# One decoder layer on one Trainium2 core: first-tile expert rows weighed after the next dots, gates and queries cut in halves, another end order

## The chip, the cores and the metric

One core of one Trainium2 chip runs the whole program. The engines are PE (TensorE matmul; PEld is its weight load), DVE (VectorE), ACT (ScalarE), POOL (GpSimd, here the issuer of gathers) and SP (SyncE, which issues most other transfers). The metric is the device time of one execution in microseconds (us); the time of a kernel is the median of its runs. Everything is 32-bit float, and each matmul of the program stands twice in the profile (two passes).

## What is computed

512 tokens, width 1024, one layer with three residual sub-layers and a final norm. The last sub-layer picks 128 expert rows for each token (8 heads, 16 each) from two tables in HBM of 16384 rows.

```python
hn = rms_norm(h, g_mix)          # 1: attention (3 branches) + chunked gMLP, merged by two gates
mg = sigmoid(merge_raw)
y = mg[0] * (o_nsa @ w_nsa_out) + mg[1] * (o_gmlp @ w_gmlp_out)
h = h + y @ w_mix_out
h = h + memory_cross_attention(rms_norm(h, g_xattn), rms_norm(mem, g_mem), w_xq, w_xkv, w_xo)
hn = rms_norm(h, g_peer)         # 3: experts
half_s, half_i = top_k(q @ sub_keys, 16)            # two halves of 128 keys
best_s, pos = top_k(half_s[0][:, None] + half_s[1][None, :], 16)
gate = softmax(best_s)
a = gelu(einsum('btd,bted->bte', hn, peer_u[expert]))
h = h + einsum('bte,bted->btd', gate * a, peer_v[expert])
return rms_norm(h, g_final)
```

## The kernel before

**Tiles and stages.** A tile is 128 tokens. Stage one takes tile 0 through sub-layers 1 and 2 (list FIRST). Stage two has 64 groups G: each gathers two rows of both tables for every token of tile 0 and adds them into h, and *beside* it tiles 1 to 3 go through sub-layers 1 and 2 (list SECOND). Stage three has 96 groups g of four rows for tiles 1 to 3; nothing else is left to be done there but the last heads' projections.

**The order beside.** It is worked out before the build. `memory_part` and the others write lists of items: `("mg", ch, c)` is a pair of merge gates (two products of 8 matmuls over 384 columns, with one sigmoid each), `("att", ch, i)` one attention head (scores, softmax, transposes, output), `("y", ...)`, `("mix", ...)` the merge and its output projection, `("norm", "x1", i)` the norm ahead of the cross-attention (its step i computes the row sums of tile i+1 on ACT, scales tile i on DVE, and turns tile i-1: PE transposes, ACT and DVE copy one half each), `("xq", ...)` and `("xa", ...)` the cross-attention's queries and heads, `("q1"/"s1"/"t1", ...)` the first picks of stage three. `spread` merges two lists by a table of costs, and `interleaved` (line 244) deals SECOND out to four places in each of the first 62 groups, by another table. ch is 0 for tile 0 and 1 for tiles 1 to 3. Every engine runs its own part of the items in this one order, and a stuck item holds back all behind it on that engine.

**One group of stage two on DVE** (line 1703): weigh the rows of the group before (`weigh0`, line 1675: expert weight = gelu times gate; it waits for ACT's gelu of that group), then dot, place 0, add a row, place 1, dot, add a row (`add_row0`, line 1686), place 2, once in eight groups the picks of the next head (`topk0`, some 35 instructions), place 3. ACT does places 0 and 1, waits for both dots, takes the gelu (line 1334), then place 2, once in eight groups the exponentials of the next head's picks (`soft`, line 1283), place 3. At the end of `topk` DVE waits for these and makes the gates. PE runs the items, and the next head's projection and scores.

**Gathers.** POOL issues one indirect gather of 128 rows (512 KB) for each expert of each table, in order. A gather of the first table waits for the dots of three groups earlier, one of the second, in stage two, for the adds of two groups earlier (two buffers), in stage three for PE's matmuls of three groups earlier.

**Stage three.** DVE takes four dots, weighs them (`weigh1`), and in the first group of each head picks the next head (`topk1`). ACT takes the gelu and makes four diagonal matrices; PE multiplies them with the gathered rows of the second table and sums over a tile in PSUM (`mix1`, line 1122). The last group of the last tile is left to DVE: it adds the PSUM sum to h (`add_out1`, line 1729), then the four rows one by one (line 1762); then comes the final norm.

**SP's queue.** Weight panels of 1 MB (`panel_turns`), each loaded when the last user of its place is done; x of tiles 1 to 3 is loaded again, over the gates of the first four channels, once all of y is there (line 639).

## Time and profile before

| | us |
|---|---|
| median of 3 runs | 2042.19 (2036.84 to 2042.98) |
| the profiled execution, its own time | 2044.01 |
| its span in the trace | 2042.2 |
| PE busy | 1713.9 (84%) |
| DVE busy | 1228.6 (60%) |
| POOL busy | 1027.5 (50%) |
| ACT busy | 554.5 (27%) |
| bytes read from HBM | 653.5 MB, 321 GB/s over the span |

The span is the time between the first and the last instruction of the trace; 1.8 us lie around it. The clock of PE that the chip granted has two levels in this trace, 1.2 GHz (0.50) and 2.4 GHz (1.00); its mean was 0.90. A busy share alone says little here, since the three stages have different limits.

### The profile page before, as it was taken

To read this page: it belongs to the slowest core of one execution; us is meant where nothing else is said; L and a number is where in the kernel's file an instruction comes from. 1 tells how busy PE (TensorE), PEld (TensorE's weight loads), DVE (VectorE), ACT (ScalarE), POOL (GpSimd) and SP (SyncE) were. 2 spreads that over 40 slices of the span, in tenths; PEclk is the share of its full clock that TensorE was granted. 3 is DMA by queue.
4 is the path that set the end of the run, shared out by engine and by line. 5 is a ranking of instruction groups with operands and counts; after the bars stand their busy time and mean duration, and the time that the engine had idled before them with its cause. 6 is when DMAs were issued, how large, how long until landed. Compare 5 with 4: busy or idle time off the path is not lost.

```text
span 2042.2 us, 18934 instructions
## 1 busy us (share of the span) xinstructions
PE 1713.9 (84%) x6032; PEld 1038.7 (51%) x6032; DVE 1228.6 (60%) x3103; ACT 554.5 (27%) x1245; POOL 1027.5 (50%) x1072
## 2 busy tenths in 40 slices
PE   7999988989889999687769899877777778777776
PEld 7988867766565657455434444333333333333322
DVE  1123137496775765755876666667666766676664
ACT  2262211043554312330312222222222222222221
POOL 0000023444332334432577777577777777777773
PEclk9799999789696999898879999999999989888998
DMA  9445558877564668765699999999999999999995
GB/s 382 164 158 214 182 193 317 309 272 287 199 232 145 213 243 330 266 214 190 229 362 420 420 420 420 417 415 418 418 420 420 420 419 416 419 419 420 420 419 227
DMA packets 165842, 656.89 MB, mean 322 GB/s; under 512 B 18672, under 2 KB 18928, under 8 KB 152944
## 3 DMA queue, kind: packets, MB, share of 16 engines
q0 software_dynamic: 147456, 536.94, 67.5%
q1 hardware_dynamic: 17136, 109.31, 13.8%
q10 hardware_dynamic: 1152, 9.44, 1.2%
q8 instruction: 49, 0.80, 0.1%
q14 instruction: 49, 0.40, 0.0%
HBM read 653.51 MB, written 2.10 MB: 321 GB/s over the span
## 4 chain that ended last, share of the span: by engine, by line
DMA 14%; POOL 12%; PE 11%; DVE 8%; issue 5%; ACT 1%; DVEq 0%; ACTq 0%; SPq 0%; POOLq 0%
PE bank L1122 9%; DMA V<-peer_v_dram,row_no 8%; POOL U L700 6%; DMA U<-peer_u_dram,row_no 6%; POOL V L700 5%; DVE U L1666 4%; PE bank L1072 2%; DMA pw<-peer_w_dram 0%; DVE hot L1642 0%; DVE hot L1644 0%; DVE sel L1646 0%; DVE h L1762 0%; ACT L1145 0%; DVE h L1686 0%; DVE hi L1618 0%
## 5 line engine op out<-in xcount | busy, mean ns | idle before, releaser
L1122 PE MATMUL bank<-V,diag 128*128 128x512 f32 x1520 | 736.1, 641 | 177.9 <-DMA V<-peer_v_dram,row_no 175.5
L700 POOL DMA_INDIRECT V<-peer_v_dram,row_no x512 | 509.5, 995 | 528.3 <-DVE h L1686 390.8
L1122 PEld LDWEIGHTS bank<-V,diag 128*128 128x128 f32 x1520 | 303.5, 204 | 598.3 <-issue 360.3
L700 POOL DMA_INDIRECT U<-peer_u_dram,row_no x512 | 506.1, 989 | 169.6 <-issue 130.1
L1666 DVE CUSTOM_DVE_ANT_0 U<-U,bank 128x1024 f32<-128x1024 f32 x384 | 445.6, 1216 | 194.6 <-DMA U<-peer_u_dram,row_no 194.5
L793 PE MATMUL bank<-hnT,W 128*128 128x128 f32 (+1 forms) x960 | 229.1, 401 | 6.2 <-DMA W<-w_panels_dram 5.4
L793 PEld LDWEIGHTS bank<-hnT,W 128*128 128x128 f32 x960 | 155.0, 204 | 73.5 <-issue 17.9
L1686 DVE SCALAR_TENSOR_TENSOR h<-V,wgt,h 128x1024 f32<-128x1024 f32 x128 | 163.9, 1281 | 2.7 <-DMA V<-peer_v_dram,row_no 2.5
L1666 DVE CUSTOM_DVE_ANT_0 U<-U,hp 128x1024 f32<-128x1024 f32 x128 | 155.8, 1218 | 10.2 <-DMA U<-peer_u_dram,row_no 10.1
L1311 ACT ACTIVATE diag<-ident,wgt 128x128 f32<-128x128 f32 x380 | 121.3, 389 | 102.0 <-PE bank L1122 91.2
L705 POOL COPY row_no<-eidx 128x16 uint32<-128x16 uint32 x32 | 7.6, 238 | 270.8 <-DVE eidx L1649 270.7
L1357 ACT ACTIVATE gel<-dot 128x4 f32<-128x4 f32 x96 | 19.6, 205 | 445.5 <-DVE dot L1666 445.5
L1671 DVE TENSOR_TENSOR wgt<-gel,gate 128x4 f32<-128x4 f32 (+1 forms) x160 | 26.1, 163 | 161.8 <-ACT gel L1357 103.5
L1072 PE MATMUL bank<-hnX,pw 128*128 128x384 f32 x256 | 92.6, 518 | 18.2 <-DMA pw<-peer_w_dram 15.8
L1072 PEld LDWEIGHTS bank<-hnX,pw 128*128 128x128 f32 x256 | 51.4, 203 | 59.2 <-DMA pw<-peer_w_dram 17.9
L1334 ACT ACTIVATE gel<-dot 128x2 f32<-128x2 f32 x64 | 13.0, 203 | 216.2 <-DVE dot L1666 215.9
L927 PEld LDWEIGHTS bank<-vsw,pt 128*128 128x128 f32 x320 | 50.5, 231 | 40.6 <-issue 39.2
L803 PE MATMUL bank<-W,yT 128*128 128x256 f32 x256 | 58.7, 392 | 5.9 <-DMA W<-w_panels_dram 5.1
L927 PE MATMUL bank<-vsw,pt 128*128 128x64 f32 x320 | 59.2, 327 | 4.6 <-issue 2.3
L793 PE MATMUL bank<-hnX,W 128*128 128x128 f32 (+1 forms) x256 | 59.0, 389 | 1.7 <-ACT hnX L1166 0.8
L1495 DVE CUSTOM_DVE_ANT_0 sm<-bank,causal 128x128 f32<-128x128 f32 (+3 forms) x64 | 31.0, 486 | 44.3 <-PE bank L917 44.2
L803 PEld LDWEIGHTS bank<-W,yT 128*128 128x128 f32 x256 | 50.2, 197 | 13.8 <-issue 5.7
(207 smaller groups left out, 1933.5 us busy)
## 6 DMA issues: line engine op xcount, KB each, us to landing
W<-w_panels_dram SPq DMA_DIRECT2D x84, 1024.0 KB, 7.0
pw<-peer_w_dram SPq DMA_DIRECT2D x8, 1152.0 KB, 8.3
pw<-peer_w_dram ACTq DMA_DIRECT2D x8, 1152.0 KB, 8.1
U<-peer_u_dram,row_no POOLq DMA_INDIRECT x512, 8.0
V<-peer_v_dram,row_no POOLq DMA_INDIRECT x512, 7.9
h<-x_dram SPq DMA_DIRECT2D x7, 512.0 KB, 9.7
gain<-gains_dram SPq DMA_DIRECT2D x7, 512.0 KB, 11.2
out_dram<-hp SPq DMA_DIRECT2D x4, 512.0 KB, 6.3
```

The costliest lines, as they stand in the source:

```text
L700: pool.indirect_dma_start(dst, None, table, bass.IndirectOffsetOnAxis(ap=row_no[:, slot, e:e + 1], axis=0)).then_inc(signal, 16)
L793: mm = pe.matmul(dst, w(k), act(k), start=(k == 0), stop=(k == k_tiles - 1))
L803: mm = pe.matmul(dst[:, n * 256:(n + 1) * 256], act(k), w[:, k, :], start=(k == 0), stop=(k == KD - 1))
L927: mm = pe.matmul(dst[:, 0:DK], pt[ch][:, (u - u0) % 3, kb * P:(kb + 1) * P], vsw[:, kb, br - 1, g * DK:(g + 1) * DK], start=(kb == 0), sto ...
L1072: mm = pe.matmul(bank[:, PROJ1, 0:N1 * P], pw[:, k, p * P:(p + 1) * P], hnX[1][:, k, :], start=(k == 0), stop=(k == KD - 1))
L1122: mm = pe.matmul(bank[:, OUT1[i] + n, :], diag1[:, g % 2, j, :], V1[g % VG][:, j, n * 512:(n + 1) * 512], start=(k == 0 and j == 0), stop= ...
L1311: ins = act.activation(diag[:, slot, j, :], ident[:], ACT.Copy, scale=wgt[:, e0 + j:e0 + j + 1])
L1357: act.activation(gel[:, k * GE:(k + 1) * GE], dot[:, k * GE:(k + 1) * GE], ACT.Gelu)\
L1495: free(dve.tensor_tensor_reduce(out=sm[ch][:, i % 3, 0:w], in0=src[:, 0:w], in1=causal[:, (3 - t) * P:(3 - t) * P + w], scale=1.0, scalar= ...
L1666: ins = dve.tensor_tensor_reduce(out=u_rows[j], in0=u_rows[j], in1=act_rows, scale=1.0, scalar=0.0, op0=ALU.mult, op1=ALU.add, accum_out=d ...
L1671: dve.tensor_tensor(wgt[:, es], gel[:, es], gate[:, slot, es], ALU.mult).then_inc(signal, 1)
L1686: dve.scalar_tensor_tensor(out=h[:, 0, :], in0=V0[:, G % VG0, j, :], scalar=wgt[:, e:e + 1], in1=h[:, 0, :], op0=ALU.mult, op1=ALU.add).th ...
```

## The change

Five edits.

1. **Weigh and add behind the next dots.** In a group of stage two DVE now takes dot, place 0, dot, place 1, and only then weighs the rows of the group before and adds them, with place 2 between the two adds.
2. **The picks' softmax one group later.** `topk` no longer waits for ACT. A new `topk_gate` does, one group on, in stage two behind the dots, in stage three behind `weigh1`; ACT's `soft` moves with it.
3. **Gates in halves.** A `("mg", ...)` item is one of the two products with its sigmoid, for tile 0 and for tiles 1 to 3, with half the cost; the table of costs deals everything out anew.
4. **Queries inside the norm.** The first two channels of the cross-attention's queries of tiles 1 to 3 are made in two parts, 256 columns (tiles 1 and 2) ahead of the last step of the norm, 128 behind it (`query_part`). x of tiles 1 to 3 is loaded again ahead of the first `mix` panel, when four of y's channels are done.
5. **The end.** DVE adds the four rows first and the PSUM sum after them; ACT takes a square root of a constant ahead of the last norm.

ACT loads a function table 182 times in the new order, 170 times in the old one (ten of the twelve for the sigmoids of the gates).

```diff
+    if n > 1:
+        out = out[:-1] + [("xqa", ch, 0), ("xqa", ch, 1)] + out[-1:]
...
-    out += spread(attention(0), spread([("mg", 0, c) for c in range(KD)], fill, cost), cost)
+    out += spread(attention(0), spread([("mg", 0, c, g) for c in range(KD) for g in range(2)], fill, cost), cost)
...
-    cost = {"att": 2, "ot": 1, "c": 5, "ks": 5, "kw": 5, "vsw": 4, "mg": 10}
-    out = out[:at] + spread(out[at:] + att, [("mg", 1, c) for c in range(EARLY_GATES)], cost)
+    cost = {"att": 2, "ot": 1, "c": 5, "ks": 5, "kw": 5, "vsw": 4, "mg": 5}
+    out = out[:at] + spread(out[at:] + att, [("mg", 1, c, g) for c in range(EARLY_GATES) for g in range(2)], cost)
...
-                if name == ("xq", 1, 0):
-
-                    sp.wait_ge(y_ready, 2 * KD)
+                if name == ("mix", 1, 0):
+
+                    sp.wait_ge(y_ready, KD + 4)
                     for t in range(1, NT):
                         tile(t)
+                if name == ("xq", 1, 0):
+
+                    sp.wait_ge(y_ready, 2 * KD)
                     gain(2)
                     gain(3)
...
+            def query_part(ch, c, lo, hi):
+                name = ("xq", ch, c)
+                if lo == 0:
+                    begin(name)
+                dst = bank[:, bank_of[name][0], lo:hi]
+                pan = panels_of(name)[0]
+                has_panel(pe, pan)
+                w = panel(pan, KD, 256)
+                for k in range(KD):
+                    mm = pe.matmul(dst, w[:, k, c % 2 * P:(c % 2 + 1) * P], hnX[ch][:, k, lo:hi],
+                                   start=(k == 0), stop=(k == KD - 1))
+                if lo:
+                    filled(mm, name)
...
+                elif key in ("xq", "xqa"):
+                    all_turned(norm_no("x", t0 + n - 1) + (key == "xq"))
+                    if ch and i < 2:
+                        query_part(ch, i, *((0, w - P) if key == "xqa" else (w - P, w)))
...
+                if hd + 1 < PH and k == TOPK_AT + 1:
+                    soft(hd + 1)
                 beside(BESIDE[G][0])
                 beside(BESIDE[G][1])
...
                     next_head0(hd + 1)
-                    soft(hd + 1)
...
-                if k == TOPK_IN and b + 1 < NB:
+                if k == TOPK_IN + 1 and b + 1 < NB:
                     soft(PICKS0 + b + 1)
...
+
+            act.activation(pst[:, 3:4], eps_col[:], ACT.Sqrt)
             final_rms(NT - 1)
...
+            def topk_gate(q, slot):
                 dve.wait_ge(soft_exp, q + 1)
                 peer.link(dve.reciprocal(pst[:, 2:3], pst[:, 1:2]))
                 dve.tensor_scalar(gate[:, slot, :], ex[:], pst[:, 2:3], None, ALU.mult).then_inc(gate_ready, 1)
...
                         dots([U0[G % UG0][:, j, :]], hp0[:], k * GE0 + j, dots0_done)
...
+                        beside(BESIDE[G][j])
+                if G == 0:
+                    gate0(0)
+                if G < ALL0 and hd + 1 < PH and k == TOPK_AT + 1:
+                    gate0(hd + 1)
+                if G:
+                    dve.wait_ge(gate_ready, (G - 1) // NG0 + 1)
+                    weigh0(G - 1)
+                    add_row0(G - 1, 0)
+                if G < ALL0:
+                    beside(BESIDE[G][2])
+                if G:
+                    add_row0(G - 1, 1)
...
-            link.link(add_out1(N1 - 1))
...
+                link.link(dve.scalar_tensor_tensor(out=h[:, N1, :], in0=V1[g % VG][:, j, :], scalar=wgt[:, e:e + 1],
+                                                   in1=h[:, N1, :], op0=ALU.mult, op1=ALU.add))
+            add_out1(N1 - 1).then_inc(out1_added, 1)
             final_norm(NT - 1)
```

On DVE in group 45 of stage two, the first behind the picks of a head: what stood there (the last rows of `topk`, then the group up to its second add; `xn` and `hnX` are the norm ahead of the queries).

```order
1014 L1649 SCALAR_TENSOR_TENSOR eidx<-sel 128x16
1015 L1653 RECIPROCAL pst<-pst 128x1
1016 L1654 TENSOR_SCALAR gate<-ex,pst 128x16
1017 L1671 TENSOR_TENSOR wgt<-gel,gate 128x2
1018 L1666 ISA U_0_157,dot<-U_0_157,hp_139 128x1024
1019 L1666 ISA dot 128x1
1020 L1402 RECIPROCAL sums<-sums 128x1
1021 L1403 SCALAR_TENSOR_TENSOR xn<-h,sums,gain_134 128x1024
1022 L1417 COPY hnX_52<-bank 128x4x128
1023 L1686 SCALAR_TENSOR_TENSOR h<-V_160,wgt,h 128x1024
1024 L1417 COPY hnX_52<-bank 128x4x128
```

And what stands there now:

```order
992 L1677 SCALAR_TENSOR_TENSOR eidx<-sel 128x16
993 L1701 ISA U_0_157,dot<-U_0_157,hp_139 128x1024
994 L1701 ISA dot 128x1
995 L1701 ISA U_0_157,dot<-U_0_157,hp_139 128x1024
996 L1701 ISA dot 128x1
997 L1682 RECIPROCAL pst<-pst 128x1
998 L1683 TENSOR_SCALAR gate<-ex,pst 128x16
999 L1706 TENSOR_TENSOR wgt<-gel,gate 128x2
1000 L1721 SCALAR_TENSOR_TENSOR h<-V_160,wgt,h 128x1024
1001 L1445 COPY hnX_52<-bank 128x4x128
```

The two dots stand ahead of gate, weight and add, and the last `xn` has moved ahead of the picks (to row 968), so that only the last copy of the norm is left behind them.

On PE at the end of that norm, before and now (`xn` is transposed there, once for each of three tiles; `hnX` times a weight panel is a query channel):

```order
409 L786 MATMUL bank<-ident,xn 128x128 x24
410 L793 MATMUL bank<-hnX_52,W_81 128x384 x16
411 L1022 MATMUL bank<-xkT,xqT_111 128x256 x6
```

```order
420 L794 MATMUL bank<-ident,xn 128x128 x16
421 L849 MATMUL bank<-hnX_52,W_81 128x256 x16
422 L794 MATMUL bank<-ident,xn 128x128 x8
423 L849 MATMUL bank<-hnX_52,W_81 128x128 x16
424 L1047 MATMUL bank<-xkT,xqT_111 128x256 x6
```

Two channels over 384 columns became two over 256 ahead of the third tile's transposes and two over 128 behind them.

On PE in the attention of tile 2, around the picks of group 28 (L1062 and, in the changed kernel, L1087 are the next head's scores, which the picks take; `hnT` times a panel is a gate product, the rows with `kwT`, `vsw` and `pr` an attention head). Before:

```order
305 L1062 MATMUL bank<-pw,pq_142 128x128 x2
306 L793 MATMUL bank<-hnT,W_79 128x384 x16
307 L917 MATMUL bank<-kwT,qT_86 128x384
308 L927 MATMUL bank<-vsw,pt_109 128x64 x3
309 L935 MATMUL bank<-ident,pr_107 128x128 x3
```

On PE at the same place now (row 315 is the same product of scores):

```order
313 L957 MATMUL bank<-ident,pr_107 128x128 x3
314 L801 MATMUL bank<-hnT,W_79 128x384 x8
315 L1087 MATMUL bank<-pw,pq_142 128x128 x2
316 L939 MATMUL bank<-kwT,qT_86 128x384
...
332 L949 MATMUL bank<-vsw,pt_109 128x64 x3
333 L957 MATMUL bank<-ident,pr_107 128x128 x3
334 L801 MATMUL bank<-hnT,W_79 128x384 x8
335 L939 MATMUL bank<-ksT,qT_86 128x512
```

The sixteen matmuls of a channel's two gates became eight ahead of the scores and eight six heads later, in the place that comes right ahead of the picks of group 28.

## Rows read from the trace of the kernel before

**Rows 1.** The profile page: what the DMA engines moved, in 40 slices of the span.

```profile
GB/s 382 164 158 214 182 193 317 309 272 287 199 232 145 213 243 330 266 214 190 229 362 420 420 420 420 417 415 418 418 420 420 420 419 416 419 419 420 420 419 227
```

**Rows 2.** Busy time by stage: stretch, its us, engines (instructions), clock, DMA share, GB/s.

```profile
288.00:1036.00 748.00, 642.44 (x2600) 449.55 (x2598) 501.46 (x1173) 236.14 (x450) 296.76 (x270) 0.86 0.70 247
1036.00:2042.00 1006.00, 807.44 (x1784) 350.85 (x1784) 663.17 (x1708) 235.63 (x619) 726.46 (x787) 0.92 1.00 409
```

**Rows 3.** Waits, POOL, steady part of stage three: engine line <- releaser: us, times, longest.

```profile
POOL U L700 <- issue: 66.4, 218, 0.3
POOL U L700 <- DVE dot L1666: 23.5, 41, 9.7
```

**Rows 4.** Waits of PE in stage two, same columns.

```profile
PE bank L786 <- DVE xn L1403: 16.0, 2, 9.8
PE bank L917 <- DVE nmax L1495: 14.3, 4, 6.7
PE bank L803 <- DMA W<-w_panels_dram: 10.2, 2, 5.1
```

**Rows 5.** Waits of DVE in stage two, same columns.

```profile
DVE wgt L1671 <- ACT gel L1334: 58.2, 12, 12.0
...
DVE h L1574 <- DMA h<-x_dram: 12.4, 1, 12.4
```

**Rows 6.** Timeline of PE, attention: start us, us, what, [idle before <- releaser].

```profile
615.39 2.04 PE L917 MATMUL bank<-ksT,qT 64*128 64x512 f32 x2 [6.09 <-DVE nmax L1495]
...
632.88 2.07 PE L917 MATMUL bank<-ksT,qT 64*128 64x512 f32 x2
...
637.64 2.07 PE L917 MATMUL bank<-ksT,qT 64*128 64x512 f32 x2
...
647.86 12.50 PE L793 MATMUL bank<-hnT,W 128*128 128x384 f32 x32
660.29 1.12 PE L917 MATMUL bank<-kwT,qT 64*128 64x512 f32 x2
```

**Rows 7.** Busy time by stretch, attention of tile 3.

```profile
609.00:648.00 39.00, 32.91 (x98) 20.13 (x97) 25.82 (x81) 17.76 (x35) 7.75 (x9) 0.50 0.42 138
662.00:693.00 31.00, 27.07 (x180) 20.29 (x180) 26.04 (x75) 20.46 (x38) 11.61 (x11) 1.00 0.64 217
```

**Rows 8.** Timeline of PE at the norm ahead of the queries.

```profile
817.99 1.97 PE L786 MATMUL bank<-ident,xn 128*128 128x128 f32 x8 [6.16 <-DVE xn L1403]
829.77 1.97 PE L786 MATMUL bank<-ident,xn 128*128 128x128 f32 x8 [9.81 <-DVE xn L1403]
832.56 12.38 PE L793 MATMUL bank<-hnX,W 128*128 128x384 f32 x32 [0.83 <-issue]
```

**Rows 9.** Timeline of PE: 32 matmuls over 256 columns, and 32 over 128.

```profile
803.88 7.07 PE L803 MATMUL bank<-W,yT 128*128 128x256 f32 x32
...
874.25 3.74 PE L1054 MATMUL bank<-hnX,pw 128*128 128x128 f32 x32
```

**Rows 10.** ACT in the attention: table loads of one line, and its longest wait.

```profile
L1196 ACT ACT_TABLE_LOAD x17 | 21.8, 1283 | 0.3
...
ACT pr L1196 <- DVE nmax L1495: 43.3, 26, 6.0
```

**Rows 11.** Timeline of DVE, stage three: first dots of a head's third group.

```profile
1885.01 1.22 DVE L1666 CUSTOM_DVE_ANT_0 U<-U,bank 128x1024 f32<-128x1024 f32 x1 [2.06 <-DMA U<-peer_u_dram,row_no]
```

**Rows 12.** Timeline of the end, all engines.

```profile
2014.74 0.94 POOL L700 DMA_INDIRECT V<-peer_v_dram,row_no  x1 [0.78 <-PE bank L1122]
...
2028.34 1.23 DVE L1729 TENSOR_TENSOR h<-bank,h 128x1024 f32<-128x1024 f32 x1 [7.70 <-PE bank L1122]
2029.60 5.25 DVE L1762 SCALAR_TENSOR_TENSOR h<-V,wgt,h 128x1024 f32<-128x1024 f32 x4
...
2036.05 1.28 ACT L1145 ACT_TABLE_LOAD   x1
```

**Rows 13.** DMA over 2020 to 2030 us, in 40 slices of 0.25 us.

```profile
GB/s 33 16 33 33 16 33 33 16 33 16 33 33 16 33 16 33 33 16 33 16 16 0 0 0 0 0 0 0 0 0 0 0 0 0 0 0 0 0 0 0
```

More of the change, by code:

```diff
@@ L219, in first_part @@
 def first_part():
-    cost = {"spatial": 2, "c": 4, "xk": 4, "xv": 7, "att": 3, "mg": 4, "norm": 3}
+    cost = {"spatial": 2, "c": 4, "xk": 4, "xv": 7, "att": 3, "mg": 2, "norm": 3}
     mem = norms("mem")
@@ L274, in panel_turns @@
             for p in panels_of(it):
-                used[p] = ("xo", 0, 1, 0) if it[0] == "xop" else results(it)[-1]
+                used[p] = ("xo", 0, 1, 0) if it[0] == "xop" else it if it[0] == "xq" else results(it)[-1]
     names = list(used)
@@ L638, in _ @@
                     sp.wait_ge(og_ready, NT)
+                if name == ("mix", 1, 0):
+                    sp.wait_ge(y_ready, KD + 4)
+                    for t in range(1, NT):
+                        tile(t)
                 if name == ("xq", 1, 0):
                     sp.wait_ge(y_ready, 2 * KD)
-                    for t in range(1, NT):
-                        tile(t)
                     gain(2)
@@ L997, in item @@
                         wp = panel(name, KD, 256)
-                        for g in range(2):
+                        for g in (it[3:] or range(2)):
                             product((f"m{g}", ch, i), lambda k: wp[:, k, g * P:(g + 1) * P], hn, KD, w)
@@ L1251, in item @@
                 elif key == "mg" or key == "y" and not gates_early(ch, i):
-                    for g in range(2):
+                    for g in (it[3:] or range(2)):
                         src = need(act, (f"m{g}", ch, i))
@@ L1750, in _ @@
                     topk1(b + 1)
+                if k == TOPK_IN + 1 and b + 1 < NB:
+                    gate1(b + 1)
                 if k == 2 and hd == 0 and i:
```

39 lines of the change are left out of this document (14 added, 25 removed).

## The prediction

> **What bounds the kernel now.** I read the slices of the page first: from the 22nd of 40 on the transfers run at 415 to 420 GB/s to the end, and before that at 130 to 385 [rows 1]. The table by stage gives the lengths: 748 us for stage two, 1006 us for stage three, with the DMA engines busy 0.70 and 1.00 of them [rows 2]; the 288 us ahead are stage one. So stage three is a stream of gathers. POOL's waits there tell how it runs: one gather is issued 0.3 us after the last, 218 times for the first table's rows alone, and what it waited for the dots is 23.5 us in 41 waits, 9.7 of it in one [rows 3]. An edit that touches neither the issue of gathers nor the start of the stream changes nothing there but its end. Stage two has PE busy for 642 of 748 us, and for part of that at the low clock (mean 0.86) [rows 2]. There time is won by taking away PE's idle time (106 us, the difference) and the slow clock, and by nothing else: DVE's waits (58.2 us for ACT's gelu, 12.4 for x [rows 5]) count only where PE waits for DVE. The waits of PE on DVE are named: 16.0 us at the norm ahead of the queries, 14.3 in the attention [rows 4].
>
> **Edit 1, dots first.** It adds no instruction and takes away DVE's wait for the gelu, up to 58.2 us [rows 5]. In those waits ACT hangs behind a product of PE's, so PE is at work: they hide behind it. When DVE gets free, its next item is served two dots later, as before. What is left is a more even row of items between peer instructions. I put it at 0; bounds are -5 and +5. The adds end later within a group, but a gather of the second table waits for those of two groups back, and at the very end of stage two the instructions up to the adds of a group are the same ones, so the stream starts at the same point.
>
> **Edit 3, gates in halves: attention.** PE idled 6.7 and 6.1 us behind the two runs of `topk` that fall in the attention: all but 1.5 us of the 14.3 [rows 4, 6]. In the new order half a pair of gates, 16 of the profile's matmuls, stands right ahead of each of these two runs; 32 of them took 12.50 us with the clock low at first [rows 6], so a half covers 5.2 to 6.2 us. That would fill both stalls, but ahead of it the heads' buffers drain in the same way as before, and DVE owes two dots more before it comes to the next head. I take half of it: -5, between 0 and -12.
>
> The clock is the larger unknown. One head of tile 3 took 4.76 us (632.88 to 637.64), and its first product 2.07 us where it takes 1.12 later, so PE was at 1.2 GHz [rows 6]; the stretch 609 to 648 is all at 0.50, the stretch 662 to 693 all at 1.00 [rows 7]. PE did heads alone ahead of the slow stretch, and a gate product, dense in matmuls, at its end: behind it the head's product is fast again [rows 6]. In the slow stretch PE binds (32.9 of 39 us busy, and 6.1 of the rest is the stall above), DVE has 25.8 us of work [rows 7]. So at the high clock 39 us could be 26 at best, 7 us of which besides the stall. With gate products every second group instead of every fourth some of it runs fast, some not, and the first stretch of this kind, in tile 1, is bound by DVE anyway. I take -5, between +3 and -12.
>
> Against it stand table loads. A sigmoid between exponentials needs its table and then the other one again. ACT's instruction order has 182 loads where it had 170. A load took 1.283 us [rows 10], so 12 are 15.4 us of ACT's time. ACT has room, since it waited 43.3 us for DVE in the attention [rows 10], but a head's transposes wait for the exponentials, and behind a gate that chain is now exposed twice as often. I take +2, between 0 and +15.
>
> In the Trainium skill, "ScalarE: Activation LUTs", section "What ACT_TABLE_LOAD costs", a switch costs a load of about 1283 ns and then a drain of about 1380 ns, 2.66 us in all. The load agrees with rows 10; by the page's figure the 12 would be an estimated 32 us instead of 15.4.
>
> The same halves in tile 0's attention, in stage one, lie in a stretch where PE hardly idles; 0.
>
> Edit 3 in sum: -5 - 5 + 2 = -8.
>
> **Edit 4, queries inside the norm.** PE's two idle times ahead of tiles 2 and 3 of the norm are 6.16 and 9.81 us, and then two queries take 12.38 us [rows 8]. In the new order 32 matmuls over 256 columns stand in the second gap: 7.07 us at the high clock; behind the norm are left 32 over 128, 3.74 us [rows 9]. Split, the two queries cost 10.8 instead of 12.38, and 7.07 of it can lie in the gap of 9.81. So the gain would be 12.38 - 3.74 = 8.6 if nothing else took the gap's place. Something does: the picks of that head stood ahead of the last scaling and now stand behind it, ahead of the last copy (the order of DVE above). PE's idle time behind `topk` moves from ahead of the last transposes to ahead of the last query parts. Counting from the transposes of tile 2, at 818: DVE scales tile 3 and copies tile 2 some 4 us on, picks (about 8.5 us: the gap of 9.81 holds the picks, a dot of 1.22 [rows 11] and a scaling of about 1.3, and the picks had begun some 1.3 ahead of it), takes two dots (2.4), a weight and an add (1.4), then copies: about 837, and the last parts end at 837 + 3.7 = 841, against 832.56 + 12.38 = 844.9. I take -4; bounds are 0 (the last copy another 4 us late) and -9 (nothing in its way).
>
> The earlier load of x takes DVE's 12.4 us away [rows 5]. DVE had caught up with PE before the norm: its next adds waited for PE again, and PE's waits for DVE name the norm and the attention, not the merge [rows 4]. 0. On SP's queue three 512 KB transfers and a wait for four channels of y now stand ahead of the first `mix` panel. That panel waits for the last channel of y in any case (PE stood 5.1 us for it [rows 4]), so the new wait is over by then. 0, at most +2.
>
> **Edit 2, softmax one group later.** In stage two it frees ACT, which DVE's picks held for some 5 us each, but PE's stalls there are for DVE. The gates (two tiny instructions) fall out of `topk`: included above. In stage three it adds a wait: behind `weigh1` of each head's second group DVE waits for ACT, which first makes four diagonals (one load's length), loads a table (1.28) and takes 16 exponentials; say 3.5 us, with the next four dots queued behind. At the head's third group DVE waited 2.06 us for its rows anyway [rows 11], and 0.5 us have gone from the picks, so the dots come 1 us late. They release gathers of three groups later, and a group's eight gathers take 8 x (0.94 + 0.3) = 10 us [rows 3, 12], so they are not needed yet. 0, at most +5.
>
> **Edit 5, the end.** PE's last matmul ends at 2028.3; then 1.24 us of PSUM sum, 5.25 us of four rows, squares, a table load of 1.28 us, the norm [rows 12]. The last gather was issued at 2014.74 [rows 12], and bytes of it moved until 2025.2 [rows 13]. So the four rows can run from 2025.2 to 2030.5, then the sum to 2031.8, against 2034.85 now: -3.1. The table load goes ahead of all that: -1.3. Sum -4.4; bounds are -6.5 (rows fully ahead of PE's last matmul, and the load) and -1.3.
>
> **Sum.** 0 - 8 - 4 + 0 - 4.4 = -16.4 us. The profiled execution took 2044.0, so it would be 2027.6; the median of the runs shown lies 1.8 lower, so in its terms 2042.2 - 16.4 = **2026 us**. About 0.3% (6.1 us) is what a measurement of this kernel can tell from no change; it puts the bound at 2036.1.
>
> **Rivals.**
> *The order gives nothing in the attention* (the stalls are moved, the clock falls as before): edits 4 and 5 are left, -8.4 us, 2034; if edit 4 fails too, -4.4, 2038. For it speaks that the picks' time on DVE is the same and that the PE work around them is, too. Against it, that the stalls of 6 us have nothing dense ahead of them now. Together 0.25.
> *The clock stays high through the attention*: the 7 us of the slow stretch in full, as much again in the slow stretches of tiles 1 and 2 and in the norm (an estimate, as they have no rows), both stalls gone (-12.8): about -34 with the rest, 2008. For it: the high clock came back with each gate product in the rows. Against: DVE bounds tiles 1 and 2. 0.08.
> The Trainium skill, "TensorE: Matmul & The Clock Gate", "What's actually happening", says that the array's default is the throttled state and that activity releases it; by that rule dense work spread more evenly favours this rival, and rows 6 and 7 agree as far as they go.
> *Slower by the tables.* If each of the 12 loads lies in a head's chain while PE waits, 15.4 us are lost in the attention, and the same switches put PE at the low clock more often, up to the +3 above; with edits 4 and 5 at half their worth (-4) that is +14 us, 2056. It decides once ACT, not DVE or PE, is what a head waits for. Against it: ACT's 43.3 us of waiting for DVE [rows 10]. 0.09.
>
> **How the numbers follow.** Forecast 0.58 (2017 to 2036), gains near nothing but the end 0.25 (2033 to 2040), high clock 0.08, tables 0.09. Faster by over 0.3%: the forecast 0.56, a third of the second case 0.08, the clock 0.08: 0.72. Within 0.3%: 0.02 and 0.17: 0.19. Slower: 0.09. To leave out no more than 2 in 10 the range goes from 2009 to 2040.
>
> **What would show it.** The waits of PE for `nmax` fall from 14.3 to under 9, those for `xn` from 16.0 to under 9 with some 4 us new for the copy of hnX; the stage from 609 us on shows the clock above 0.50; the end shows four adds ahead of the PSUM sum and no table load behind the squares; stage three keeps its length but for 4 us, with DVE waiting some 3 us for the exponentials at each second group. It is wrong if stage two is not 10 to 14 us shorter, or if POOL's waits for dots grow over 30 us.

## The result, and the profile of the changed kernel

| | before | after |
|---|---|---|
| median, us | 2038.62 (5 runs, 2036.67 to 2042.98) | 2010.64 (5 runs, 2008.86 to 2014.28) |
| profiled execution | 2044.01 | 2014.28 |
| its span | 2042.2 | 2012.5 |

The ratio is 0.9861, 95% interval 0.9844 to 0.9877: 28 us less, where -16.4 was forecast. 2010.6 is inside the range (2009 to 2040), 15 below the predicted 2026; 3.6 of that is that the kernel before came out at 2038.6 in five runs instead of 2042.2 in three.

Where the 29.7 us between the two spans went, by marks that both traces have:

| stretch | before, us | after, us | change | forecast |
|---|---|---|---|---|
| start to the first attention head of tile 1 | 486.1 | 484.4 | -1.7 | 0 |
| attention: to the first product of `y` | 208.3 | 185.5 | -22.8 | -8 |
| merge and its output: to the first transposes of `xn` | 116.3 | 119.1 | +2.8 | 0 |
| norm and queries: to the first cross-attention scores | 34.8 | 31.5 | -3.3 | -4 |
| to the last adds of stage two | 188.0 | 189.0 | +1.0 | 0 |
| from there to the end | 1008.7 | 1003.0 | -5.7 | -4.4 |

Each row but one is within 3 us of its forecast; the attention is not. Busy time by stretch (columns as in [rows 2]), the attention of the kernel before:

```profile
486.14:694.45 208.31, 184.31 (x746) 117.80 (x745) 148.66 (x436) 111.39 (x216) 75.66 (x72) 0.78 0.63 215
```

The attention of the changed kernel, and its stage two and stage three (for [rows 2]):

```profile
484.44:669.95 185.51, 170.99 (x741) 109.53 (x741) 146.33 (x431) 115.64 (x220) 80.94 (x68) 0.85 0.67 233
...
288.00:1010.00 722.00, 629.81 (x2630) 445.98 (x2628) 506.30 (x1167) 243.19 (x454) 321.08 (x269) 0.88 0.71 256
1010.00:2012.00 1002.00, 801.40 (x1784) 348.69 (x1784) 664.65 (x1709) 235.93 (x620) 727.37 (x788) 0.93 1.01 411
```

PE does the same matmuls in both but for four of the next head's scores (0.9 us), which fell into the stretch before and fall behind it now (746 and 741 records; the fifth begins at the very edge). It is busy 171.0 us with them instead of 184.3, 13.3 less. Without the 0.9 that leaves 12.4 us of clock (mean 0.78, now 0.85). The rest, 9.5 us, is idle time: 24.0 us before, 14.5 now. This split, busy time of nearly the same matmuls against idle time, serves below for every version, with that 1 us as its grain.

Waits in stage two, for [rows 4] and [rows 5], first of PE:

```profile
PE bank L1061 <- DVE xpn L1617: 11.7, 2, 10.1
...
PE bank L849 <- issue: 7.7, 2, 4.5
...
PE bank L939 <- DVE nmax L1523: 7.0, 2, 4.3
...
PE bank L794 <- DVE xn L1431: 5.3, 1, 5.3
```

and of DVE:

```profile
DVE wgt L1706 <- ACT gel L1361: 9.7, 2, 7.8
```

`nmax` fell from 14.3 to 7.0 and `xn` from 16.0 to 5.3, with 7.7 new ahead of the query parts (named "issue" there): the forecast's marks, but that it had some 4 us for the last. DVE's wait for the gelu fell from 58.2 to 9.7 us.

PE in the attention, the stretch of [rows 6]:

```profile
600.23 1.12 PE L939 MATMUL bank<-ksT,qT 64*128 64x512 f32 x2
606.88 2.04 PE L939 MATMUL bank<-ksT,qT 64*128 64x512 f32 x2 [4.28 <-DVE nmax L1523]
611.60 2.07 PE L939 MATMUL bank<-ksT,qT 64*128 64x512 f32 x2
616.36 2.07 PE L939 MATMUL bank<-ksT,qT 64*128 64x512 f32 x2
621.96 2.07 PE L939 MATMUL bank<-ksT,qT 64*128 64x512 f32 x2
626.58 6.93 PE L801 MATMUL bank<-hnT,W 128*128 128x384 f32 x16
633.44 1.12 PE L939 MATMUL bank<-kwT,qT 64*128 64x512 f32 x2
```

Four heads begin at the low clock behind the stall, where seven did before; then one of the two products of a pair of gates comes (16 records), and the head's product is back at 1.12 us.

The norm and the queries, for [rows 8]:

```profile
795.36 1.97 PE L794 MATMUL bank<-ident,xn 128*128 128x128 f32 x8 [5.28 <-DVE xn L1431]
800.59 8.77 PE L849 MATMUL bank<-hnX,W 128*128 128x256 f32 x32 [3.26 <-issue]
809.20 1.04 PE L794 MATMUL bank<-ident,xn 128*128 128x128 f32 x8
814.69 5.17 PE L849 MATMUL bank<-hnX,W 128*128 128x128 f32 x32 [4.46 <-issue]
```

The parts took 8.77 and 5.17 us (7.07 and 3.74 in [rows 9]): part of each ran at the low clock.

The end, for [rows 12], all engines:

```profile
1986.98 0.94 POOL L708 DMA_INDIRECT V<-peer_v_dram,row_no  x1 [0.78 <-PE bank L1147]
1988.77 14.00 PE L1147 MATMUL bank<-V,diag 128*128 128x512 f32 x32 [2.06 <-DMA V<-peer_v_dram,row_no]
...
1994.88 1.28 ACT L1420 ACT_TABLE_LOAD   x1
...
1996.18 0.20 ACT L1420 ACTIVATE pst<-eps_col 128x1 f32<-128x1 f32 x1
1999.93 5.25 DVE L1800 SCALAR_TENSOR_TENSOR h<-V,wgt,h 128x1024 f32<-128x1024 f32 x4 [4.87 <-DMA V<-peer_v_dram,row_no]
2005.21 1.22 DVE L1766 TENSOR_TENSOR h<-bank,h 128x1024 f32<-128x1024 f32 x1
```

The four rows stand ahead of the PSUM sum, the table load is out of the way. The rows began 12.95 us behind the last gather's issue, not 10.5, because their data came later. Waits of DVE in stage three:

```profile
DVE pst L1682 <- ACT ex L1308: 64.3, 21, 3.1
```

That is edit 2's new wait, 21 times 3.1 us, as forecast ("some 3 us"); POOL's waits for dots in the steady part are 20.9 us (23.5 in [rows 3]), so nothing came of it.

### The profile page after: what moved, and what is told of

It reads as the page before. It is cut to its first block, busy times and chain, and to the rows that moved or that the text cites. A ratio compares the mean times of both kernels' runs of the same rounds, so it can differ in the third digit from the quotient of the medians.

```text
span 2012.5 us, 19092 instructions
## 1 busy us (share of the span) xinstructions
PE 1695.7 (84%) x6064; PEld 1033.3 (51%) x6064; DVE 1235.6 (61%) x3103; ACT 570.1 (28%) x1258; POOL 1052.7 (52%) x1072
## 4 chain that ended last, share of the span: by engine, by line
DMA 15%; PE 12%; POOL 11%; DVE 7%; issue 5%; ACT 1%; DVEq 0%; POOLq 0%; SPq 0%; ACTq 0%
DMA V<-peer_v_dram,row_no 11%; PE bank L1147 9%; POOL U L708 6%; POOL V L708 5%; DVE U L1701 3%; DMA U<-peer_u_dram,row_no 3%; PE bank L1097 2%; DMA pw<-peer_w_dram 0%; ACT diag L1336 0%; DVE h L1800 0%; DVE hot L1670 0%; DVE hot L1672 0%; DVE sel L1674 0%; ACT hnX L1169 0%; ACT L1308 0%
## 5 line engine op out<-in xcount | busy, mean ns | idle before, releaser
L708 POOL DMA_INDIRECT V<-peer_v_dram,row_no x512 | 530.2, 1035 | 478.0 <-DVE h L1721 338.5
L801 PEld LDWEIGHTS bank<-hnT,W 128*128 128x128 f32 x960 | 155.5, 204 | 73.6 <-issue 17.2
L1383 ACT ACTIVATE gel<-dot 128x4 f32<-128x4 f32 x96 | 19.6, 205 | 496.6 <-DVE dot L1701 496.6
L1097 PE MATMUL bank<-hnX,pw 128*128 128x384 f32 x256 | 92.0, 515 | 19.5 <-DMA pw<-peer_w_dram 17.2
L865 PE MATMUL bank<-blk,W 128*128 128x14 f32 (+1 forms) x256 | 48.2, 359 | 6.5 <-DMA W<-w_panels_dram 6.5
```

The source lines that it names most:

```text
L708: pool.indirect_dma_start(dst, None, table, bass.IndirectOffsetOnAxis(ap=row_no[:, slot, e:e + 1], axis=0)).then_inc(signal, 16)
L801: mm = pe.matmul(dst, w(k), act(k), start=(k == 0), stop=(k == k_tiles - 1))
L865: mm = pe.matmul(cols_c, w[k // 8][:, k % 8, c * P:(c + 1) * P], blk[:, i, k, :, lo:hi], start=(k == 0), stop=(k == BLOCK // 2 - 1))
L1097: mm = pe.matmul(bank[:, PROJ1, 0:N1 * P], pw[:, k, p * P:(p + 1) * P], hnX[1][:, k, :], start=(k == 0), stop=(k == KD - 1))
```

## The experiments

Every difference in us below is the ratio to the kernel before, on the same chip, times its median there (2038.6 to 2042.0); the interval is 95%. "Attention" is the stretch of the table above in the profiled execution, "y to the last adds" the three stretches behind it.

### One edit alone, and all but one

The edits were taken apart along the diff of the change: edit 3 alone, edits 1 and 2 alone, and the changed kernel without each. e1_gates is the kernel before with these lines, and the lists, the other tables of costs and two loops to match:

```diff
-        return [("m0", ch, i), ("m1", ch, i)]
+        return [(f"m{it[3]}", ch, i)]
...
-    cost = {"att": 2, "ot": 1, "c": 5, "ks": 5, "kw": 5, "vsw": 4, "mg": 10}
+    cost = {"att": 2, "ot": 1, "c": 5, "ks": 5, "kw": 5, "vsw": 4, "mg": 5}
```

> The kernel before with edit 3 alone (gates in halves). Theory A, the attention's gain of 22.8 us comes from the gates in halves (a half product covers the stall behind the picks, and the heads run at the high clock for longer): 18 to 23 us faster than the kernel before, PE's waits for nmax 7 to 9 us instead of 14.3. Theory B, it comes from edits 1 and 2 (two dots ahead of weight and adds, picks without a wait for ACT): at most 8 us faster, the forecast's own size. Theory C, it needs both: 8 to 15 us faster here, and as little with edits 1 and 2 alone.

e2_no_gates is the changed kernel with all of them the other way round:

> The changed kernel without edit 3 (gates in pairs, as before; edits 1, 2, 4, 5 kept). Theory A: 18 to 23 us slower than the changed kernel, so only 5 to 10 us faster than the kernel before, with the stalls for nmax back at 12 to 15 us and the first slow stretch back at about 39 us. Theory B: 20 us or more faster than the kernel before. Theory C: 8 to 15 us faster than the kernel before.

e3_dots is the kernel before with edits 1 and 2, e4_no_dots the changed kernel without them (the same lines the other way round); of the lines those of edit 1 on DVE:

```diff
-                if G:
-                    weigh0(G - 1)
...
                         dots([U0[G % UG0][:, j, :]], hp0[:], k * GE0 + j, dots0_done)
-                    if G:
-                        add_row0(G - 1, j)
+                        beside(BESIDE[G][j])
+                if G:
+                    weigh0(G - 1)
+                    add_row0(G - 1, 0)
```

> The kernel before with edits 1 and 2 alone (weigh and add behind the next dots, the picks' softmax one group later). Theory A: within 4 us of the kernel before, although DVE's wait for the gelu falls from 58 to about 10 us, since PE was at work during those waits. Theory B: 15 to 20 us faster. Theory C: 4 to 10 us faster.

> The changed kernel without edits 1 and 2 (3, 4, 5 kept). Theory A: as fast as the changed kernel within 4 us, 24 to 30 us faster than the kernel before, with DVE's wait for the gelu back above 50 us and of no consequence. Theory B: 15 to 20 us slower than the changed kernel. Theory C: 8 to 15 us slower than the changed kernel.

e5_queries is the kernel before with edit 4 alone, e6_old_end the changed kernel with the old order at the end:

```diff
-            act.activation(pst[:, 3:4], eps_col[:], ACT.Sqrt)
...
+            link.link(add_out1(N1 - 1))
             for j, e in enumerate(experts):
...
-            add_out1(N1 - 1).then_inc(out1_added, 1)
```

> The kernel before with edit 4 alone (two query channels in two parts, x loaded again ahead of the merge's output). The changed kernel without edit 3 was 17 us faster than the kernel before, where edits 4 and 5 were forecast at 8.4. Theory D, edit 4 does more than its 4 us, since its items change the shares by which the whole list is dealt out to the groups: 10 to 14 us faster here, and the attention (from the first head of tile 1 to the first merge product, 208.4 us in the kernel before) is shorter by 5 us or more. Theory E, edit 4 is worth the forecast 3 to 5 us, all of it between the norm and the first cross-attention head (34.8 us in the kernel before), and the attention keeps its length within 3 us.

> The changed kernel without edit 5 (PSUM sum first, table load behind the squares). The forecast's term: 4.4 us slower than the changed kernel. By the trace of the changed kernel, where the last gather of the second table landed 13 us after its issue and DVE waited 4.9 us for it, the four adds began late and only some 2 us are won: 2 us slower. In both cases from the last gather's issue to the last instruction it is 1 to 5 us longer than the 25.5 us of the changed kernel.

And e10_adds_early, the changed kernel without edit 1:

```diff
                 for j in range(GE0):
...
                         dots([U0[G % UG0][:, j, :]], hp0[:], k * GE0 + j, dots0_done)
-                        beside(BESIDE[G][j])
+                        if j == 0:
+                            beside(BESIDE[G][0])
+                    if G:
+                        add_row0(G - 1, j)
```

> The changed kernel with edit 1 undone in stage two (weights and first add ahead of the second dot, as before) and edit 2 kept (the picks' softmax one group later). Undoing edits 1 and 2 together had made it some 8 us faster than the changed kernel. If the order of adds and dots costs those: 6 to 10 us faster than the changed kernel here. If the later softmax costs them (in stage three, or at the heads' ends): within 3 us of the changed kernel. If the 8 us came from differences between chips: within 3 us as well, and then the pair run side by side has to tell.

Measured:

| kernel | edits | against before, us | attention: us / PE busy | y to the last adds |
|---|---|---|---|---|
| before | none | 0 | 208.3 / 184.3 | 339.1 |
| e1_gates | 3 | -19.6 (-23.7 to -15.5) | 191.8 / 177.0 | 338.6 |
| e3_dots | 1, 2 | +0.6 (-2.0 to +3.1) | 196.7 / 177.1 | 344.6 |
| e5_queries | 4 | -22.0 (-26.1 to -17.7) | 189.6 / 170.4 | 335.6 |
| e2_no_gates | 1, 2, 4, 5 | -17.7 (-21.2 to -14.3) | 190.3 / 170.1 | 338.4 |
| e4_no_dots | 3, 4, 5 | -39.8 (-44.2 to -35.5) | 185.8 / 172.7 | 332.9 |
| e10_adds_early | 2, 3, 4, 5 | -39.2 (-43.8 to -34.7) | 180.0 / 166.5 | 335.1 |
| e6_old_end | 1 to 4 | -24.1 (-28.3 to -19.8) | 185.6 / 171.1 | 338.8 |
| after | 1 to 5 | -28.3 (-31.8 to -25.1) | 185.5 / 171.0 | 339.6 |

Three things follow. Edit 3 alone is as fast as theory A said, and edits 1 and 2 alone nothing, so theories B and C fall (e3's attention starts 2.4 us later and is 11.6 shorter, and up to the last adds 5.5 of that are lost again; the runs show no gain). But A falls short as well: without edit 3 the kernel keeps 17.7 us where 5 to 10 were expected, since edit 4 alone brings 22.0, even more than theory D had; theory E falls. The singles don't add up: 19.6 + 22.0 is more than the whole change. And edit 1 costs 10.9 us in the full change (-39.2 against -28.3, intervals apart), where A had expected no effect. Edit 2 makes no difference: e4, without it, and e10, with it, are at -39.8 and -39.2.

Edits 3 and 4 win in different ways. In e1's attention PE's idle time falls from 24.0 to 14.7 us (its waits for `nmax` are 5.9 us) and its busy time by 7.3. In e5 the waits for `nmax` stay at 12.8 us, the idle time falls only to 19.3, and the busy time falls by 13.9. So e1 shows the stalls behind the picks covered, as the forecast had it. But what the halves do by themselves is not shown: edit 3 deals out anew, too, and by the two order lists e1's attention heads stand up to three of the four-a-group places further forward than before, 1.0 on average (e5's up to two, 1.2 on average). No run has the halves with the heads in their old places.

Without edit 5 the changed kernel is 4.2 us slower by the two ratios, whose intervals overlap. In the traces it is from the last adds of stage two to the end that it is longer, 1009.4 against 1003.0 us. Its end shows the old order, with the load exposed:

```profile
2002.56 1.23 DVE L1763 TENSOR_TENSOR h<-bank,h 128x1024 f32<-128x1024 f32 x1 [7.75 <-PE bank L1147]
2003.82 5.25 DVE L1798 SCALAR_TENSOR_TENSOR h<-V,wgt,h 128x1024 f32<-128x1024 f32 x4
...
2010.26 1.28 ACT L1170 ACT_TABLE_LOAD   x1
```

### What of edit 4 shortens the attention

Edit 4 touches nothing in the attention. But its two items have a cost of 3.5 each in the table by which the whole list is dealt out to the groups. The total grows by 7, and the attention heads move up to two places forward against the groups, and so against the picks, which stay at fixed groups. e12_free_queries keeps the edit and takes this away (against e5_queries, cut out of its line); e11_before61 only moves the items forward, by another number and by one to three places for the heads:

```diff
-            "xqa": 3.5
+            "xqa": 0
```

> The kernel before with edit 4, but the cost of the two new items set to 0 in the table that deals the list out: every item up to the end of the norm then stands in the same group and place as in the kernel before, and only the cut queries and the earlier load of x are left of edit 4. Deal theory (edit 4's 22 us came from its cost of 7 more in the table, which moves the attention's items one to two places forward against the groups): 3 to 6 us faster than before, attention 205 to 209 us. Rival (the earlier load of x, or other panel turns on SP's queue): 15 us or more faster, attention 192 us or less.

```diff
-BESIDE_GROUPS = 62
+BESIDE_GROUPS = 61
```

> The kernel before with one number changed: the list beside is dealt out to the first 61 groups instead of 62, and none of the five edits. Deal theory: the same forward shift of the attention's items, so 10 to 20 us faster than before, attention 188 to 198 us. Rival (the shift alone does nothing): within 4 us of before.

e12 came out at +1.2 us (-2.0 to +4.5), e11 at -17.1 (-20.4 to -13.9). Busy time in the attention, first e12, then e11, then e5:

```profile
484.51:692.80 208.29, 184.21 (x745) 117.83 (x744) 148.64 (x436) 111.36 (x216) 75.49 (x72) 0.78 0.64 215
```

```profile
484.50:684.04 199.54, 180.03 (x742) 115.62 (x741) 145.73 (x430) 106.40 (x212) 73.01 (x70) 0.79 0.63 220
```

```profile
484.83:674.47 189.64, 170.36 (x742) 109.39 (x741) 146.65 (x433) 105.35 (x212) 74.68 (x70) 0.84 0.67 232
```

With the old deal the attention is the old one to 0.02 us, so the cut queries and the earlier load of x do nothing there; the deal does it. Of e11's 17 us 8.8 lie in the attention and 7.5 between the norm and the first scores (27.3 instead of 34.8 us); there, too, the items stand elsewhere against the picks.

Even the -4 of the queries themselves needs the new places. In e12 the first parts stand in the group behind the picks, and PE waits ahead of them as it did before:

```profile
816.32 1.97 PE L794 MATMUL bank<-ident,xn 128*128 128x128 f32 x8 [6.16 <-DVE xn L1428]
828.75 10.07 PE L849 MATMUL bank<-hnX,W 128*128 128x256 f32 x32 [10.46 <-issue]
838.65 1.04 PE L794 MATMUL bank<-ident,xn 128*128 128x128 f32 x8
```

Norm and queries took 35.8 us there, 31.5 in e5 and after.

Does a denser deal help in general? The kernel before, with 60 and with 63 groups:

> The kernel before, dealt out to 63 groups instead of 62: the attention's items move back against the groups by half a group. If fewer groups of DVE's work beside the attention are what shortens it (61 groups had made the whole 17 us faster), the effect goes the other way by as much: 5 to 17 us slower. If it is a matter of which item meets the picks, it has no direction: between 10 us faster and 10 slower.

> The kernel before, dealt out to 60 groups. If the effect goes with the density: another 5 to 15 us faster than the 61 groups' 2022.7 us. If it is a matter of which item meets the picks: anything between 2015 and 2040 us, not in line with 61 and 62.

| groups | against before, us | attention: us / PE busy |
|---|---|---|
| 63 | -1.6 (-4.3 to +1.0) | 213.9 / 189.5 |
| 62 (before) | 0 | 208.3 / 184.3 |
| 61 | -17.1 (-20.4 to -13.9) | 199.5 / 180.0 |
| 60 | -13.3 (-17.2 to -9.4) | 202.0 / 185.4 |

No line through these: from 63 to 61 the attention gets shorter, then not. The 5.6 us that 63 groups lose in the attention come back later. So density alone doesn't decide it, which fits the other reading, that it matters which item meets the picks. Which meeting costs how much was not worked out.

### The clock

e7_filler adds work: a product that nobody reads, where heads stand alone.

```diff
+FILL_GROUPS = (21, 22, 29, 30)
...
+                if G in FILL_GROUPS:
+                    for _ in range(8):
+                        pe.matmul(bank[:, PROJ0, 256:512], ident[:], causal[:, 0:256], start=True, stop=True)
```

> The kernel before with work added: in groups 21, 22, 29 and 30 of stage two, where the attention heads stand alone, PE takes eight more matmuls over 256 columns each (a product whose result nobody reads), 3.5 us each time at the high clock, 7 at the low one, 14 to 28 us of PE time in all. Clock theory (dense products between the heads bring the high clock, and that is a good part of what the halves won): the slow stretch of 39 us behind the first head of 512 columns loses at least 8 us of its low-clock time, and the whole is between 10 us faster and 3 us slower than before. Stall theory (the halves only filled the time behind the picks, the clock is chance): the clock behind the added matmuls stays at 0.50 as before, and the whole is 10 to 25 us slower.

-8.8 us (-12.4 to -4.9), with more to do (the profiled execution, 2037.8 us, is 7 above the median). Its attention, and the added matmuls in it alone:

```profile
486.83:687.15 200.32, 183.88 (x809) 122.05 (x808) 148.35 (x436) 110.82 (x216) 76.28 (x72) 0.87 0.65 223
...
486.83:687.15 200.32, 19.33 (x64) 15.62 (x64) 0.87 0.65 223
```

The 64 added records take 19.3 us; the other 745 take 183.9 - 19.3 = 164.6 us instead of 184.3. So PE is busy as long as before, and nearly all of the 8.0 us by which the attention is shorter is idle time, 16.4 instead of 24.0. In the slow stretch of [rows 7]:

```profile
625.87 2.07 PE L918 MATMUL bank<-ksT,qT 64*128 64x512 f32 x2
...
630.49 4.61 PE L1098 MATMUL bank<-causal,ident 128*128 128x256 f32 x16
635.03 1.12 PE L918 MATMUL bank<-ksT,qT 64*128 64x512 f32 x2
637.56 1.12 PE L918 MATMUL bank<-ksT,qT 64*128 64x512 f32 x2
```

The head's product goes from 2.07 us (1.2 GHz) to 1.12 (2.4 GHz) right behind the dense stretch. The places at 513 and 529 us do the same, here the second (at 602 the clock was high anyway):

```profile
526.19 1.22 PE L918 MATMUL bank<-kwT,qT 64*128 64x256 f32 x2
...
528.67 6.01 PE L1098 MATMUL bank<-causal,ident 128*128 128x256 f32 x16
534.61 0.70 PE L918 MATMUL bank<-kwT,qT 64*128 64x256 f32 x2
```

That is shown: a dense product between the heads brings the high clock, and here it more than paid for itself. The Trainium skill, "TensorE: Matmul & The Clock Gate", "What's actually happening", calls the throttled state the default and activity what releases it; this row agrees.

The next step of the theory was that the stall behind the picks starts the slow stretch, so that a gate product right there should end it. e15_one_move moves the next pair of gates up to the second head of tile 3 in the kernel before; e17_moves62 and e16_moves61 move two halves in the same way in the changed kernel without edit 1, dealt out to 62 and 61 groups:

```diff
+ahead(SECOND, ("mg", 1, 5), ("att", 1, 33))
```

> The kernel before with one item moved: the pair of gate products that stood behind the heads of tile 3's first half stands ahead of the second of them, where PE waited 6.1 us behind the picks; seven heads come behind it instead, and every other item keeps its place. Theory (the low clock lasts from the stall behind the picks to the next gate product, some 2.2 us for each of seven heads): stall of 6.1 us gone or under 2, no head product of 512 columns at 2.07 us between them, the attention 14 to 21 us shorter, the whole 10 to 20 us faster. Rival (the stall is only moved, or the clock has other reasons): within 4 us of before.

```diff
+ahead(SECOND, ("mg", 1, 3, 0), ("att", 1, 11))
+ahead(SECOND, ("mg", 1, 5, 0), ("att", 1, 36))
```

(with 61 groups `("att", 1, 37)` in the second line)

> The changed kernel with edit 1 undone in stage two and two half products moved ahead of the head that waits for the picks, one in tile 1 and one in tile 3 (62 groups). Theory: stall of 4.3 us and three to four slow heads of 2.2 us gone in tile 3, 2.3 us and some 3 us in tile 1: 8 to 16 us faster than the 2001 us without the moves. Rival (at this point DVE's work of each group sets the pace): within 3 us of it.

> The same two moves in the version dealt out to 61 groups (1998 us without them). Theory: stalls of 5.6 and 4.3 us and six slow heads gone: 8 to 16 us faster than that. Rival: within 3 us.

e15: -7.6 us (-11.0 to -3.9), short of the 10 to 20 expected. Its profiled execution took 2041.2 us, 9 above its median, and has the attention only 2.4 us shorter, so the trace shows less than the runs. PE in it:

```profile
608.44 12.06 PE L799 MATMUL bank<-hnT,W 128*128 128x384 f32 x32 [6.68 <-DVE nmax L1501]
620.43 1.12 PE L923 MATMUL bank<-ksT,qT 64*128 64x512 f32 x2
622.63 1.12 PE L923 MATMUL bank<-ksT,qT 64*128 64x512 f32 x2
625.84 1.09 PE L923 MATMUL bank<-ksT,qT 64*128 64x512 f32 x2 [0.83 <-DVE nmax L1501]
628.24 1.80 PE L923 MATMUL bank<-ksT,qT 64*128 64x512 f32 x2
632.72 2.07 PE L923 MATMUL bank<-ksT,qT 64*128 64x512 f32 x2
```

The stall stayed: by this row the moved product itself waited until DVE had read a head's scores behind the picks (`nmax`). The order hands out PSUM's banks in turn, and `begin` makes a product wait until the last contents of its bank were read, so the product, in this place, did not fill the stall. In e17 and e16 it is the same (4.31 and 4.26 us ahead of the moved product). The clock came back with the product and fell again four heads later, with 0.83 us as the only idle time that PE's rows name between. So the stall is not what starts every slow stretch. In the changed kernel the moves gave nothing to speak of: -42.1 (-47.2 to -36.7) and -42.3 (-47.2 to -37.4), where the same versions without them have -39.2 and -41.6. The slow heads at 600 to 620 us are gone in both, and others appear between 528 and 550: PE busy in the attention is 168.2 and 160.9 us, 166.5 and 161.8 without the moves. They appear where the moved product is now missing. Heads and gate products there, first of e10 (without the moves), then of e17:

```profile
538.59 0.91 PE L939 MATMUL bank<-ksT,qT 64*128 64x384 f32 x2
...
546.96 5.33 PE L801 MATMUL bank<-hnT,W 128*128 128x384 f32 x16
```

```profile
538.67 1.65 PE L946 MATMUL bank<-ksT,qT 64*128 64x384 f32 x2
...
548.24 1.65 PE L946 MATMUL bank<-ksT,qT 64*128 64x384 f32 x2
...
555.48 6.46 PE L808 MATMUL bank<-hnT,W 128*128 128x384 f32 x16
```

e10 has gate products at 527.72 and 546.96, e17 none from 526.3 to 555.48. Here the theory falls, at least as a recipe: a moved product is taken from somewhere. What makes the clock fall among heads, and why the good deals have less of it, stays open.

### A version that beats both

The changed kernel without edit 1, dealt out to 61 and to 60 groups; and the changed kernel once more, without a change:

```diff
-BESIDE_GROUPS = 62
+BESIDE_GROUPS = 61
```

> The changed kernel with edit 1 undone in stage two and the list dealt out to 61 groups. Deal theory: the shift is spent once edit 4's costs have made it, what comes is another set of places; 0 to 5 us faster than the 2001 us of the same kernel with 62 groups, from the picks of group 52, which fall beside the products of the output projection there, so that PE's wait of 10 us for xpn goes. If that wait is only moved: within 3 us of it, or slower.

> The changed kernel with edit 1 undone in stage two, dealt out to 60 groups (1998 us with 61, 2001 with 62). The last groups of stage two gave back 10 us with 61, since they have nothing beside them and run at the pace of DVE and the gathers; with 60 they give back more: within 4 us of 1998 us.

> The changed kernel itself, beside the other three on one chip: 2009 to 2014 us, ratio 0.984 to 0.988. If instead it comes out below 2004, the 10 us that undoing edit 1 won were a difference between chips.

| kernel | median, us | against before, us |
|---|---|---|
| e14_after_again | 2012.0 | -27.8 (-31.2 to -24.1) |
| e10_adds_early (62) | 2000.8 | -39.2 (-43.8 to -34.7) |
| e13_best61 | 1998.4 | -41.6 (-45.1 to -38.2) |
| e20_best60 | 2002.7 | -41.2 (-46.4 to -37.0) |
| e16_moves61 | 1997.3 | -42.3 (-47.2 to -37.4) |

The last four can't be told apart; all beat the changed kernel by 11 to 15 us. In e13 the wait for `xpn`, 9.2 us in e10, is gone, as expected (2.1 at most), and the last projections of stage two start 13 us earlier than in e10 (942.6 against 955.6), but its last adds only 5.4 us earlier (992.3 against 997.6): the last groups give the rest back.

## Why the prediction was right or wrong

**The step that failed** is the attention, -22.8 us where -8 was forecast, and it failed in two places. In the term "Edit 3 in sum: -5 - 5 + 2 = -8" the clock was mis-sized: -5 against a measured 12.4. And edit 4 was put at nothing in the attention, without a reason given: its term looks only at the norm, the queries and the load of x. The runs show in its place that edit 4 alone shortens the attention by 18.7 us (208.3 to 189.6 in e5), and by 0.02 us when its items have no cost in the table (e12). The three parts of the -8:
- *Clock, -5 (+3 to -12).* Measured 12.4 us, just beyond the far bound. The mechanism was named (dense products bring the high clock back, e7 shows it), its size was not: the working priced one slow stretch of 39 us and let half of it stand. PE's busy time, 184.3 us at a mean clock of 0.78, tells at once that there was more to win. The cause given for it, edit 3's products, is only a part: edit 4 alone lowers the busy time by 13.9 us, edit 3 alone by 7.3.
- *Picks' stall, -5 (0 to -12).* `nmax` 14.3 to 7.0, -7.3, and 9.5 us of idle time in all: the right mechanism, a little small, and within its bounds.
- *Table loads, +2 (0 to +15).* The groups of loads for exponentials and for sigmoids in the attention of the changed kernel (count, busy and mean ns of one, idle time ahead; 17 and 4 of them before):

```profile
L1221 ACT ACT_TABLE_LOAD x16 | 20.5, 1283 | 0.3
...
L1279 ACT ACT_TABLE_LOAD x8 | 10.3, 1283 | 0.1
```

  PE waited 1.1 us for ACT's exponentials there (2.6 before), so no loss shows, and the "tables" rival had no price here. "ScalarE: Activation LUTs" in the Trainium skill, "What ACT_TABLE_LOAD costs", adds a drain of about 1.38 us to each load of 1283 ns. The load is the same here, the drain doesn't show: in the end rows above the load of 1.28 us at 1994.88 is followed by its function at 1996.18, with 0.02 us between. The measurement decides: 1.28 us.

**Edit 4** was sized right where it was looked for (-3.3 between norm and scores, forecast -4), and wrong as a term: alone it is worth -22.0. That the table of costs deals everything out anew was on record for edit 3; edit 4's two items have a price in the same table. With that price at 0 the edit is worth nothing (+1.2): in e12 the copy of tile 2, which the first query parts need, stands behind the picks, and PE's wait of 10.46 us ahead of those parts eats the gain. The merge, put at 0 with at most +2 for the earlier load of x, grew by 2.8 us, by 1.4 with edit 4 alone.

**Edit 1** at 0 was right for what it was argued from (58.2 us of gelu wait, 11.8 in e3, which won nothing: +0.6) and wrong in company: 10.9 us slower with the others in place, outside the bounds of 5. The two traces are 13.6 us apart: 1.9 ahead of the attention, 5.5 in it (180.0 to 185.5), 4.4 between `y` and the last adds, 1.7 behind them. The place is not firm, though: e4, as fast as e10, has 185.8 us in the attention and 332.9 behind it. Nothing that was argued shows why. "When DVE gets free, its next item is served two dots later, as before" counted the dots ahead of an item and not how weight, two adds and item stand to PE's next need; that this is the cause wasn't tried.

**Edit 2** at 0: right, its wait of 3.1 us is there, and e4 and e10 are the same without and with it (e10 makes the gates ahead of the dots, though). **Edit 5** at -4.4: 4.2 by the runs, whose intervals overlap, 6.4 by the traces of with and without. The four rows start 2.5 us later behind the last issue than assumed, since the last data came later; the mechanism holds.

**The rivals.** "The clock stays high" (0.08, 2008 us) came nearest in time and named the larger part. It was not borne out as it stood: the clock was not high throughout (mean 0.85), nor were both stalls gone (7.0 us of `nmax` left). "The order gives nothing" had 0.25 and was refuted by e1 and e5. "Slower by the tables" had 0.09; no loss shows. The prediction's own mark of being wrong, stage two not 10 to 14 us shorter, has come in: it is 24 us shorter at the last adds. That the median lies inside the range is in part luck: what edit 4's costs did is in no case that the prediction had.

## What to carry to other kernels

Where a table deals work out to fixed slots, every edit that adds a cost to it moves everything; measure an edit first with its cost at 0, and the deal by itself (one number gave 17 of 28 us here). Where the same engine's matmuls take longer than at the high clock, compare busy time for the same count of records before looking for idle time. Take each edit out of the finished change once: one that is free alone can cost 10 us in company.

## What was unexpected of the hardware

- Added work made the kernel faster: 64 records, 19.3 us of PE time, -8.8 us in all, since the matmuls around them took 19.7 us less and 7.6 us of idle time went.
- The low clock came back among heads without a long stall: in e15 after 0.83 us of idle time, 8 us behind a product of 12 us; in the changed kernel the heads from 633 us on, at 2.5 us each and without a product between, stayed at 1.12 us until the next one at 648.
- The same program repeats its attention closely: 185.5 and 185.6 us in two profiled executions of the changed kernel, 208.31 and 208.29 in two kernels with the same deal.
